# Paired squares in the norms of a two-layer decoder trunk, and a channel mixer begun tile by tile

**Profile.** The page is one execution under the profiler, slowest core; times in us unless marked ns, Lnnn a source line. Parts: engine busy times, 40 slices in busy tenths (PEclk is TensorE's granted clock), DMA queues, the critical chain, the costliest instruction groups (busy, mean ns, idle before and its releaser), DMA issues.

```text
span 2397.7 us, 37862 instructions; the slowest of 8 cores (2388.7 to 2397.7 us)
## 1 busy us (share of the span) xinstructions
PE 2294.2 (96%) x13806; PEld 1149.6 (48%) x14032; DVE 1153.8 (48%) x1825; ACT 957.7 (40%) x1472; POOL 211.3 (9%) x240
## 2 busy tenths in 40 slices
PE   5899999999999999999999999999999999999997
PEld 1466554444444444444456655444444444444444
DVE  3456654443545534344474664444444454434346
ACT  4677763223533211112267767232353440302124
POOL 4200110000101000000020001000000000000001
PEclk8899999999999999999999999999999999999998
DMA  7421683335500333332552049332342022322304
GB/s 172 63 29 20 89 133 36 36 36 82 76 10 1 40 40 36 41 39 36 129 92 29 11 76 112 70 45 36 58 76 35 1 27 36 45 36 36 44 1 141
DMA packets 170292, 128.86 MB, mean 54 GB/s; under 512 B 6912, under 2 KB 143488, under 8 KB 170112
## 3 DMA queue, kind: packets, MB, share of 16 engines
q0 software_dynamic: 139680, 80.92, 28.1%
q1 hardware_dynamic: 30432, 45.51, 7.3%
HBM read 190.14 MB, written 16.78 MB: 86 GB/s over the span
## 4 chain that ended last, share of the span: by engine, by line
PE 91%; ACT 3%; DVE 3%; issue 3%; DMA 0%; SPq 0%; ACTq 0%; POOL 0%; DVEq 0%; POOLq 0%
PE ps L485 91%; ACT pb L436 1%; DVE A L449 1%; ACT sq L436 0%; DVE x L449 0%; DMA x<-xT 0%; ACT ps L436 0%; DVE hm L449 0%; ACT rstd L436 0%; DVE kT L461 0%; ACT aT L436 0%; DVE vz L461 0%; ACT P L436 0%; DVE E L723 0%; DVE E L442 0%
## 5 line engine op out<-in xcount | busy, mean ns | idle before, releaser
L485 PE MATMUL ps<-A,wsl 128*128 128x512 bf16 x3749 | 846.4, 380 | 12.5 <-DVE A L449 3.8
L485 PEld LDWEIGHTS ps<-A,wsl 128*128 128x128 bf16 x3840 | 374.0, 98 | 458.1 <-issue 18.1
L485 PE MATMUL ps<-hid,wsl 128*128 128x512 bf16 (+2 forms) x2137 | 447.1, 368 | 7.5 <-DVE x L442 5.5
L436 ACT ACTIVATE T<-ps 128x512 f32<-128x512 f32 x288 | 171.2, 596 | 630.3 <-PE ps L485 615.4
L442 DVE TENSOR_TENSOR x<-ps,x 128x512 f32<-128x512 f32 (+2 forms) x336 | 221.3, 665 | 316.2 <-PE ps L485 300.4
L485 PEld LDWEIGHTS ps<-hid,wsl 128*128 128x128 bf16 x2176 | 210.2, 99 | 242.2 <-issue 6.0
L436 ACT ACTIVATE pb<-ps 128x1024 bf16<-128x1024 f32 (+1 forms) x320 | 275.8, 895 | 61.4 <-PE ps L485 59.7
L442 DVE TENSOR_TENSOR hid<-T 128x512 bf16<-128x512 f32 x256 | 176.2, 692 | 251.3 <-ACT T L436 251.3
L449 DVE SCALAR_TENSOR_TENSOR T<-T,ps 128x512 f32<-128x512 f32 x160 | 107.1, 686 | 246.3 <-PE ps L485 211.7
L436 ACT ACTIVATE sq<-x 128x512 bf16<-128x512 f32 (+2 forms) x240 | 132.1, 594 | 170.0 <-PE ps L485 128.3
L436 ACT ACTIVATE T<-ps,halfb 128x512 f32<-128x512 f32 x128 | 87.9, 687 | 244.0 <-PE ps L485 241.1
(11 more groups left out here) (131 smaller groups left out, 1988.1 us busy)
## 6 DMA issues: line engine op xcount, KB each, us to landing
wsl<-w_ff POOLq DMA_DIRECT2D x64, 512.0 KB, 7.0
x<-xT SPq DMA_DIRECT2D x64, 256.0 KB
wsl<-w_in POOLq DMA_DIRECT2D x30, 512.0 KB, 10.4
wsl<-w_xkv POOLq DMA_DIRECT2D x16, 512.0 KB, 10.5
xsave<-x SPq DMA_DIRECT2D x32, 256.0 KB
x<-xsave SPq DMA_DIRECT2D x32, 256.0 KB
wsq<-w_qkv POOLq DMA_DIRECT2D x24, 256.0 KB, 6.6
outT<-x SPq DMA_DIRECT2D x24, 256.0 KB
```

Of the source, the lines that this page charges most:

```text
L436: P.add("act", [lambda h: h.activation(out=o, in_=i_, func=func, scale=sc, bias=bi)], [out], [in_] + more, 175 + 0.833 * size(out) + 90 * ...
L485: fns.append(lambda h, o=o, l_=l_, r_=r_, start=start, stop=stop, kw=kw: h.matmul(o, lhsT=l_, rhs=r_, start=start, stop=stop, **kw))
```

**Timings so far.**

- time, median of 3 runs: 2398.74 us (2395.89 to 2828.28)
- profiled execution, its time / span in the trace: 2399.41 / 2397.7 us
- TensorE busy: 2294.2 us, 96%
- VectorE / ScalarE / GpSimd busy: 1153.8 / 957.7 / 211.3 us
- chain that ended last: PE 91%, ACT 3%, DVE 3%, issue 3%
- TensorE waits in all, longest kinds: for squares (sq) 22.6 us in 22 waits, for normed tiles (A) 18.3 in 7, for attention weights (pb) 16.4 in 34
- idle of TensorE, 0 to 90 / 2370 to 2398 us: 36 / 17 us

**Computes.**

```python
def rmsnorm(x, g):
    y = x * lax.rsqrt(jnp.mean(x * x, axis=-1, keepdims=True) + EPS)
    return y * g

for l in range(2):                                   # x: (2048, 1024) on each core
    h = rmsnorm(x, norm_mix_g[l])
    proj = h @ w_in[l]                               # 5384 columns
    y_a = pool_mixer(proj[a]) @ w_branch_a[l]        # trailing means over 2, 4, 8, 16 positions
    y_b = forgetting_attention(q, k, v, logf) @ w_branch_b[l]   # 8 heads of 64, causal
    y_c = spatial_gating(gelu(proj[c])) @ w_branch_c[l]
    x = x + (g_a * y_a + g_b * y_b + g_c * y_c) @ w_out[l]
    hx, hm = rmsnorm(x, norm_xattn_g[l]), rmsnorm(mem, norm_mem_g[l])
    x = x + cross_attention(hx @ w_xq[l], hm @ w_xkv[l]) @ w_xo[l]   # 4 heads, 256 memory tokens
    hf = rmsnorm(x, norm_ffn_g[l])
    x = x + jnp.square(jax.nn.relu(hf @ w_ff1[l])) @ w_ff2[l]        # 4096 hidden
return rmsnorm(x, final_norm_g)
```

**Patch.** Norms can sum two squared blocks on GpSimd or VectorE (in turn) before the ones-matmul: four matmuls instead of eight. This is used for all 512-token norms except those of the first layer's input and those of tiles 2 and 3 before the cross-attention, and except the last tile of the final norm. The shifted sums of the pooling go from VectorE to GpSimd. The memory norm and the first gating step move from the fourth to the third head pair. The last norm before the channel mixer gets PSUM bank 7 for itself; the first group of the mixer runs tile by tile with four weight slices held, using banks 0 to 6 until tile 3, and the mixer's temporaries (Tf) have buffers of their own. The softmax weights of the cross-attention have eight buffers of their own instead of four for tiles 1 to 3.

```diff
-        def norm_tile(src, gcol, dst, bank=None, tw=TT, aside=()):
+        def norm_tile(src, gcol, dst, bank=None, tw=TT, aside=(), pair=()):
             b = banks() if bank is None else bank
-            for dc in range(8):
+            step = 2 if pair else 1
+            for dc in range(0, 8, step):
                 s_ = Sq()
-                act(s_[:, 0:tw], src(dc), AF.Square)
-                mms([(ps[:, b, 0:tw], ones_bf[:, :], s_[:, 0:tw], dc == 0, dc == 7, {})])
+                if pair:
+                    two = (T(), T())
+                    for i in range(2):
+                        act(two[i][:, 0:tw], src(dc + i), AF.Square)
+                    tt(s_[:, 0:tw], two[0][:, 0:tw], two[1][:, 0:tw], ALU.add, eng=pair[dc // 2])
+                else:
+                    act(s_[:, 0:tw], src(dc), AF.Square)
+                mms([(ps[:, b, 0:tw], ones_bf[:, :], s_[:, 0:tw], dc == 0, dc + step == 8, {})])
...
+        PAIR = ("pool", "dve", "pool", "dve")
+
         def norm_x(t, gcol):
-            norm_tile(lambda dc: xsl(dc, t), gcol, lambda dc: Asl(dc, t))
+            norm_tile(lambda dc: xsl(dc, t), gcol, lambda dc: Asl(dc, t), pair=PAIR)
...
-                                tt(dst[:, 16 - keep:16 + TT], src[:, 16 - keep:16 + TT], src[:, 16 - keep - by:16 + TT - by], ALU.add)
+                                tt(dst[:, 16 - keep:16 + TT], src[:, 16 - keep:16 + TT], src[:, 16 - keep - by:16 + TT - by], ALU.add, eng="pool")
...
-            merge(attention(2), both(allqkv(3), pool_) + rows(3))
...
-            merge(attention(3), gate_u[:1] + [mem_norm] + both(gate_u[1:], kv))
+            merge(attention(2), gate_u[:1] + [mem_norm] + both(allqkv(3), pool_) + rows(3))
+            merge(attention(3), both(gate_u[1:], kv))
...
-            xm = Area(MR + 24576, 8192)
-            px_rr = RR([place("px", [128, 2, 512], BF16, t_.base) for t_ in Tg] + [xm.put("px", [128, 2, 512], BF16) for i in range(4)])
+            xm = Area(MR + 16384, 16384)
+            px_t = [place("px", [128, 2, 512], BF16, t_.base) for t_ in Tg]
+            px_m = RR([xm.put("px", [128, 2, 512], BF16) for i in range(8)])
...
-                p_ = px_rr()
+                p_ = px_t[hh] if t == 0 else px_m()
...
-                    norm_tile(lambda dc: xsl(dc, t - 2), vb + 52, lambda dc: Asl(dc, t - 2), bank=xo_b())
-            norm_x(NTT - 1, vb + 52)
+                    norm_tile(lambda dc: xsl(dc, t - 2), vb + 52, lambda dc: Asl(dc, t - 2), bank=xo_b(), pair=PAIR)
+            bk7 = RR(range(7))
+            norm_tile(lambda dc: xsl(dc, NTT - 1), vb + 52, lambda dc: Asl(dc, NTT - 1), bank=7, pair=PAIR)
...
+            Tf = RR([place("Tf", [128, 512], F32, CR + 2048 * i) for i in range(4)])
...
-                for q in range(4):
-                    w1 = Wts(full(w_ff1[l, :, fg * 1024 + q * 256:fg * 1024 + q * 256 + 256]))
-                    for jj, t in TORD:
-                        b = banks()
-                        proj(w1, jj * 128, lambda dc: Asl(dc, t), b)
-                        t_ = T()
+                w1s = [] if fg else [Wts(full(w_ff1[l, :, q * 256:q * 256 + 256])) for q in range(4)]
+                for q, jj, t in ([(q, jj, t) for q in range(4) for jj, t in TORD] if fg else
+                                 [(q, jj, t) for t in range(NTT) for q in range(4) for jj in range(2)]):
+                    if True:
+                        if len(w1s) == q:
+                            w1s.append(Wts(full(w_ff1[l, :, fg * 1024 + q * 256:fg * 1024 + q * 256 + 256])))
+                        b = banks() if fg or t + 1 == NTT else bk7()
+                        proj(w1s[q], jj * 128, lambda dc: Asl(dc, t), b)
+                        t_ = Tf()
...
-                    norm_tile(part, VPL * DEPTH, part, tw=w, aside=(1, 4, 6) if t >= 2 else ())
+                    norm_tile(part, VPL * DEPTH, part, tw=w, aside=(1, 4, 6) if t >= 2 else (), pair=PAIR if t < 3 else ())
```

**Forecast.** The prediction took TensorE, busy 2294 of 2398 us, to bound the kernel. From 2399 us it took 16 for matmuls left out and 8 for waits, and added 3 for longer norms: 2378 us, range 2364 to 2396.

**Effect.** Faster: a run takes 0.89% less time than it did.

The changed kernel took 2375.51 us (median of 5 runs), the kernel before 2397.91 us beside it: a ratio of 0.9911, 95% interval 0.9896 to 0.9927, or about 21 us less. The profiled execution's span is 2376.2 us against 2397.7 us.

The account below looks back on a forecast made before the run.

Parts of the forecast that it names:

- Pairing removes TensorE's work: Nineteen full norms in both layers and the final norm: 76 ones-matmuls of 512 columns fewer, 16.4 us, nearly all on the path.
- longer norm chains: Paired norms take 1 to 2 us longer; where TensorE has little else to run, perhaps 3 us come back.
- The mixer's start removes waits: Before the channel mixer, TensorE's wait for the last norm goes: 5 us in the second layer, 1 us in the first.
- The attention part: Stretch with the memory projections: the earlier memory norm may return 2 us; moving pooling sums off VectorE gives about nothing.
- The way to a slower kernel: GpSimd sums queue behind waiting weight loads; each of 19 paired norms stops TensorE about 2 us: 2413 us; slower by over 2%: 0.03.

**Why the prediction was right, and which terms were off.**

The forecast was 2378 us, about 21 us less; the kernel took 2375.5 us, a ratio of 0.9911 (0.9896 to 0.9927), about 21 us less than the kernel beside it. Two nearly equal causes make it, and each was measured alone: the matmuls that the paired squares leave out, 0.53 to 0.59%, and the waits of TensorE that the mixer's new start removes, 0.51 to 0.57%. With both taken back, and the rest of the change left in, the kernel took 1.0021 of the time before; with the pairing and the mixer's old start 0.9962, with the mixer's new start and no pairing 0.9964, with both 0.9911.

1. **Pairing removes TensorE's work.** The forecast took 76 matmuls of 512 columns at 0.216 us, 16.4 us, and gave 3 us back for longer norm chains: 13 us. The trace has 180 loads of the matrix of ones for 256, so 76 fewer, and with only the pairing taken back the time rose by 0.53%, 12.7 us. With the mixer's old start the pairing was worth 0.59%, 14 us. This step was right in size, within the intervals. About half of what is given back lies at the passage to the second layer, where four paired norms should save 3.5 us and saved 1.4; the forecast's reason, that TensorE has little else to run in such places, was not tested.

2. **The mixer's start removes waits: right mechanism, too small.** The forecast gave 5 us in the second layer and 1 in the first, for one wait of 2.5 us and the clock after it. Alone, the new start brought 0.57% (1.0021 to 0.9964), 13.7 us: from the output projection to the mixer's second matrix the first layer took 256.8 us instead of 261.2 and the second 256.9 instead of 265.0, so 4.4 + 8.1 = 12.5 us. With neither pairing nor the new start TensorE (core 1) was idle for 2.9 us of 740 to 800 us and for 4.5 us of 1890 to 1950 us, where the clock also averaged 0.89 over 30 us (3.3 us more); with the new start alone it was idle for none of this. That accounts for 2.9 of the 4.4 us and for 7.8 of the 8.1. The term was under half of what it should have been because only the longest wait was read. The short ones ahead of it, for single squared blocks and for another tile's norm, went too. The new start is two edits, the order tile by tile and the bank for the last norm with seven left for the others; the new order with eight banks was not run, so how the gain divides between them is open.

3. **The attention part: wrong sign.** The forecast had the earlier memory norm return 2 us, because one stretch of the slowest core had 3.4 us idle and a clock of 0.89. That loss comes and goes by core and execution and does not follow the memory norm. In the kernel before three of the eight cores have it there, 2.9 to 3.4 us idle at a clock of 0.89 or 0.94, most of it with no wait that the profile shows; the other five wait only 0.4 to 1.2 us. With the pooling sums and the memory norm put back in their old places no core of the profiled execution has it, at most 0.5 us of the stretch being idle. In the changed kernel the slowest core has one like it in the first layer (26.89 of 30 us busy, clock 0.89, DMA engines 88% busy). Its cause stays open. With the part put back the stretch ahead of the output projection is 2.1 and 2.2 us shorter, and the slowest core's time the same within its interval (0.9909 against 0.9911). So this part cost 4 to 5 us on a typical core instead of returning 2. Which of its two halves does it is open.

4. **The sum.** Forecast: 16 and 8 us less, 3 more. Measured by the slowest core: 13 to 14 us for the pairing, 12 to 14 for the mixer's start, and about 5 back (the 1.0021 of the kernel with neither); a difference of two such ratios is uncertain by some 5 us. The median core of the executions counted says much the same: 10 to 13 us, 11 to 14, and 5 for the attention part. The pairing was forecast rightly; that the total came out within 3 us was luck, since the errors of the second and third terms, 6 to 8 us each and of opposite sign, nearly cancel.

5. **The way to a slower kernel** was that GpSimd's sums stop TensorE at each norm. In the changed kernel this doesn't happen: on every core TensorE waits about 2.1 us in all for paired sums, in seven waits, and each time for one of VectorE's, never for one of GpSimd's. But it is near. With the mixer's old order in a ring of seven PSUM banks it waited 9.0 us or more on every core, in three waits, for sums of GpSimd, and the profiled execution took 2406.47 us, longer than the kernel before. With the same old order and eight banks it waited 3.2 us in two, and the kernel took 0.9962 of the time before.

**What to carry to other kernels.**

Where one engine is busy 96% of the time, count its instructions: a term worked out as instructions times their spacing held to a few us, while terms read off single waits were out by half or had the wrong sign. Read all waits of a stage and compare cores before giving a loss to a line of code: a loss that comes and goes between cores and layers is no sign that the work beside it is the cause. An undoing that leaves one leftover, here seven banks instead of eight, can shift a static order of instructions by more than the effect that is measured, so see that the stages that it shouldn't touch come out as in the kernel before.

**What the runs showed of the hardware.**

VectorE and GpSimd hold each other up when both read their inputs from SBUF, and which of them waits differs. In the changed kernel (core 6), VectorE's and then GpSimd's timeline:

```profile
1209.79 6.39 DVE L449 SCALAR_TENSOR_TENSOR A<-x,vecs,rstd 128x512 bf16<-128x512 f32 x8
...
1913.98 1.67 DVE L442 TENSOR_TENSOR sq<-T,T 128x512 bf16<-128x512 f32 x1
...
1917.07 0.69 DVE L442 TENSOR_TENSOR sq<-T,T 128x512 bf16<-128x512 f32 x1 [0.21 <-ACT T L436]
```

```profile
1210.80 1.53 POOL L442 TENSOR_TENSOR sq<-T,T 128x512 bf16<-128x512 f32 x1 [0.78 <-ACT T L436]
...
1913.84 1.26 POOL L442 TENSOR_TENSOR sq<-T,T 128x512 bf16<-128x512 f32 x1 [18.29 <-PE ps L485]
```

VectorE's sum beside GpSimd's at 1913.98 us took 1.67 us, the next one alone 0.69 us, and the run of eight multiplications that met GpSimd's sum at 1210.80 us took 6.39 us. In the kernel with the old order and seven banks (core 1) the same meeting went the other way:

```profile
1221.41 5.37 DVE L449 SCALAR_TENSOR_TENSOR A<-x,vecs,rstd 128x512 bf16<-128x512 f32 x8
```

```profile
1222.14 6.37 POOL L442 TENSOR_TENSOR sq<-T,T 128x512 bf16<-128x512 f32 x1 [0.52 <-ACT T L436]
```

VectorE's eight took 5.37 us and ended at 1226.78 us. GpSimd's one sum took 6.37 us instead of 1.3 and ended 1.7 us after them, and TensorE waited 4.17 us for it. On all eight cores the longest sum of that kernel is 6.37 to 6.38 us, against a median of 1.27.

The Trainium skill, "SBUF — State Buffer", section "SBUF: two separate sides", says that a VectorE instruction with two inputs in SBUF and a GpSimd instruction that reads SBUF share a pair of ports as a lock held for the whole instruction. These rows agree with that. They add that GpSimd can lose to a whole run of VectorE instructions, not to one.

A wait of TensorE can cost more than its length by the clock. In the changed kernel's first layer (core 6), after 2.69 us of idle:

```profile
338.20 0.46 PE L485 MATMUL ps<-vz,pb 128*128 128x65 bf16 x5 [2.69 <-issue]
...
340.76 3.40 PE L485 MATMUL ps<-A,wsl 128*128 128x512 bf16 x8
344.09 0.41 PE L485 MATMUL ps<-wcm,gvb 128*64 128x128 bf16 x8
344.44 0.24 PE L485 MATMUL ps<-vz,pb 128*128 128x65 bf16 x2
344.51 3.62 PE L485 MATMUL ps<-A,wsl 128*128 128x512 bf16 x16
```

Eight matmuls take 3.33 us to the next start, 0.42 each, which is the level of 1.2 GHz. From 344.51 us on, 16 show 3.62 us, the level of 2.4 GHz. The granted clock of the 30 us stretch is 0.89, so 3.3 us were lost beside the 2.69. Not every such wait has it. After the 2.2 us for a GpSimd sum with the pairing, the old start and eight banks, the clock stayed at 1.00; a stretch with a wait of 2.15 us, with neither the pairing nor the new order and with seven banks, stands at 0.94. What tells the two apart was not found.
